# Reordering the heads of a memory attention, and three pieces of a gated recurrence's tail, in a two-layer kernel

### What is the reference?

```python
# end of the mixer: o is the recurrence's output, y_a a gated convolution
o = o * lax.rsqrt(jnp.mean(o * o, axis=-1, keepdims=True) + EPS)
o = o * hgrn_norm.reshape(HGRN_HEADS, HGRN_DV)
y_b = (o * jax.nn.silu(g)).reshape(bsz, seq, HGRN_WIDTH)
x = x + jnp.einsum('bsm,md->bsd', jnp.concatenate([y_a, y_b], axis=-1), w_out)

def memory_cross_attention(h, m, w_q, w_kv, w_o):      # 4 heads of 256
    q = jnp.einsum('bsd,de->bse', h, w_q).reshape(bsz, seq, XATTN_HEADS, XATTN_HEAD_DIM)
    k, v = jnp.split(jnp.einsum('bmd,de->bme', m, w_kv), 2, axis=-1)
    ...
    s = jnp.einsum('bshd,bmhd->bhsm', q, k) * (XATTN_HEAD_DIM ** -0.5)
    p = jax.nn.softmax(s, axis=-1)
    o = jnp.einsum('bhsm,bmhd->bshd', p, v).reshape(bsz, seq, D_MODEL)
    return jnp.einsum('bse,ed->bsd', o, w_o)
```

### What does the change do?

On TensorE the scores, turns and weighted sums become functions of the head and are called interleaved, with the scores of head 0 between query units 2 and 3. ScalarE and VectorE get their pieces in a matching order. Two banks change places in the rotation behind the attention. In the mixer's tail VectorE takes state step 15 ahead of filler part 14, and filler parts 15 and 16 ahead of the gate's product of the second half.

```diff
--- before.py
+++ after.py
@@ -706,19 +706,17 @@
 
 
             proj_turned("q", 2, XTT, "ev_a")
-            for j in range(1, 4):
-                for c in range(2):
-                    proj_t("q", j, c, 8, 128, XTT, "ev_a")
-            e.wait_ge(s["ev_a"], READ_AT["q", 3])
-            for h in range(4):
+            def scores(h):
                 b = take(("xs", h))
+                e.wait_ge(s["ev_a"], READ_AT["q", h])
                 for i in range(2):
                     for c in range(2):
                         m = e.matmul(banks[b][:, i * 256:(i + 1) * 256], QX[:, 2 * h + c, i * 128:(i + 1) * 128],
                                      KM[:, 2 * h + c, :], start=c == 0, stop=c == 1)
                 full["xs", h] = done(m)
                 freed[b] = ("xs_e", h + 1)
-            for h in range(4):
+
+            def turn_shares(h):
                 b = take(("xt", h))
                 e.wait_ge(s["xs_p"], h + 1)
                 for mt in range(2):
@@ -726,7 +724,8 @@
                         m = e.transpose(banks[b][:, mt * 256 + i * 128:mt * 256 + (i + 1) * 128], PX[:, 2 * h + i, mt * 128:(mt + 1) * 128], ident)
                 full["xt", h] = done(m)
                 freed[b] = ("xt_d" if h % 2 else "xt_a", h // 2 + 1)
-            for h in range(4):
+
+            def weigh(h):
                 b = take(("xo", h))
                 e.wait_ge(s["xt_d" if h % 2 else "xt_a"], h // 2 + 1)
                 for dc in range(2):
@@ -735,6 +734,24 @@
                                      PT[:, mt, h, :], start=mt == 0, stop=mt == 1)
                 full["xo", h] = done(m)
                 freed[b] = ("xo_c", h + 1)
+
+            for j in range(1, 4):
+                for c in range(2):
+                    proj_t("q", j, c, 8, 128, XTT, "ev_a")
+                if j == 2:
+                    scores(0)
+            scores(1)
+            scores(2)
+            turn_shares(0)
+            scores(3)
+            turn_shares(1)
+            weigh(0)
+            turn_shares(2)
+            weigh(1)
+            turn_shares(3)
+            weigh(2)
+            weigh(3)
+            rotation[0][3], rotation[0][4] = rotation[0][4], rotation[0][3]
 
             def o_lhs(k, i):
                 if k % 2 == 0 and i == 0:
@@ -1420,19 +1437,29 @@
 
             high_and_square(2, 2, 0)
             e.dma_start(MOE, moe).then_inc(s["l_g"], 16)
-            for j in range(4):
-                ahead(("q", j))
-                copy_out(("q", j), QX[pair(j)])
-            for h in range(4):
+            def weights_of(h):
                 e.wait_ge(s["xs_mx"], h + 1)
                 for i in range(2):
                     a = 2 * h + i
                     m = e.activation(PX[:, a, :], banks[bank_at["xs", h]][:, i * 256:(i + 1) * 256], ACT.Exp, scale=xsc[:, i:i + 1],
                                      bias=xmx[:, a:a + 1], accum_out=xsm[:, a:a + 1])
                 m.then_inc(s["xs_e"], 1)
-            for h in (0, 2):
+
+            def turned_shares(h):
                 e.wait_ge(s["pe_done"], full["xt", h])
                 e.activation(PT[:, :, h, :], banks[bank_at["xt", h]][:, :].rearrange("p (m t) -> p m t", m=2), ACT.Copy).then_inc(s["xt_a"], 1)
+
+            for j in range(3):
+                ahead(("q", j))
+                copy_out(("q", j), QX[pair(j)])
+            ahead(("q", 3))
+            weights_of(0)
+            copy_out(("q", 3), QX[pair(3)])
+            weights_of(1)
+            turned_shares(0)
+            weights_of(2)
+            weights_of(3)
+            turned_shares(2)
             for h in range(4):
                 e.wait_ge(s["pe_done"], full["xo", h])
                 e.activation(OT[pair(h)].f, banks[bank_at["xo", h]][:, :].rearrange("p (c t) -> p c t", c=2), ACT.Copy).then_inc(s["xo_c"], 1)
@@ -2110,7 +2137,7 @@
                         m = e.scalar_tensor_tensor(out=dst[:, h, :], in0=SR[(j - 1) % 4][:, h, :], scalar=EB[:, h, 16 * (j - 1) + 15:16 * (j - 1) + 16],
                                                    in1=banks[b][:, h * 128:(h + 1) * 128], op0=ALU.mult, op1=ALU.add)
                     m.then_inc(s["hs_s"], 1)
-                if j < 15:
+                if j < 14:
                     fill_mix(j)
                 if j == 8:
                     gate_half(0)
@@ -2123,9 +2150,10 @@
                     scale_half(0)
                 if j == 12:
                     low_of_half(0)
-            gate_half(1)
+            fill_mix(14)
             fill_mix(15)
             fill_mix(16)
+            gate_half(1)
             mean_of_half(1)
             scale_half(1)
             low_of_half(1)
@@ -2156,14 +2184,21 @@
                     m = e.tensor_scalar(PX[:, 2 * h + i, :], PX[:, 2 * h + i, :], xri[:, 2 * h + i:2 * h + i + 1], None, ALU.mult)
                 m.then_inc(s["xs_p"], 1)
 
-            most(0)
-            for h in range(1, 4):
-                most(h)
-                shares(h - 1)
-            shares(3)
-            for h in (1, 3):
+            def turned_shares(h):
                 e.wait_ge(s["pe_done"], full["xt", h])
                 e.tensor_copy(PT[:, :, h, :], banks[bank_at["xt", h]][:, :].rearrange("p (m t) -> p m t", m=2)).then_inc(s["xt_d"], 1)
+
+            most(0)
+            ahead(("q", 3))
+            shares(0)
+            most(1)
+            most(2)
+            shares(1)
+            shares(2)
+            most(3)
+            turned_shares(1)
+            shares(3)
+            turned_shares(3)
             for h in range(4):
                 e.wait_ge(s["xo_h"], h + 1)
                 low_of(OT[pair(h)], OTH[pair(h)]).then_inc(s["xo"], 1)
```

### What did one profiled run look like?

The page is one execution under the profiler, slowest core; times in us unless marked ns, Lnnn a source line. Parts: engine busy times, 40 slices in busy tenths (PEclk is TensorE's granted clock), DMA queues, the critical chain, the costliest instruction groups (busy, mean ns, idle before and its releaser), DMA issues.

```text
span 1212.5 us, 18552 instructions
## 1 busy us (share of the span) xinstructions
PE 1187.2 (98%) x7712; PEld 1048.3 (86%) x7712; DVE 897.4 (74%) x950; ACT 724.7 (60%) x842; POOL 120.6 (10%) x137
## 2 busy tenths in 40 slices
PE   8999999999999999999999999999999999999998
PEld 6978997978888887888878879999899998989897
DVE  5897686557878888788888788678757865755554
ACT  5855224455777676776767455677877734544432
POOL 0100000000000000000000200038723410000000
PEclk8999999999999999999999999999999999999999
DMA  7434234525789899898997356432335456555552
GB/s 276 174 139 139 105 112 159 183 81 228 296 317 366 293 369 343 316 348 312 369 339 296 140 201 217 174 101 92 101 126 174 138 150 208 174 183 200 191 192 105
DMA packets 38611, 255.42 MB, mean 211 GB/s; under 512 B 4240, under 2 KB 6672, under 8 KB 10752
## 3 DMA queue, kind: packets, MB, share of 16 engines
q1 hardware_dynamic: 34800, 247.64, 56.5%
q10 hardware_dynamic: 3728, 6.61, 1.6%
HBM read 253.15 MB, written 1.08 MB: 210 GB/s over the span
## 4 chain that ended last, share of the span: by engine, by line
PE 78%; DVE 9%; ACT 6%; issue 4%; POOL 1%; DMA 1%; DVEq 0%; ACTq 0%
PE bank L446 21%; PE bank L448 21%; PE bank L447 21%; DVE r L1824 4%; ACT r L1253 3%; PE bank L456 2%; PE bank L885 1%; PE bank L618 1%; PE bank L1117 1%; POOL f L2686 1%; DMA f<-in_weights 1%; PE bank L678 1%; PE bank L717 1%; PE bank L497 1%; PE bank L849 1%
## 5 line engine op out<-in xcount | busy, mean ns | idle before, releaser
L446 PE MATMUL bank<-r,r 128*128 128x512 f32 (+6 forms) x1952 | 648.8, 332 | 10.1 <-DVE r L1824 7.2
L1824 DVE TENSOR_TENSOR r<-f,r 128x2048 fp32r<-128x2048 f32 (+2 forms) x239 | 540.6, 2267 | 142.2 <-ACT r L1253 141.8
L448 PE MATMUL bank<-r,r 128*128 128x512 f32 (+6 forms) x1952 | 638.6, 327 | 0.0
L447 PE MATMUL bank<-r,r 128*128 128x512 f32 (+6 forms) x1952 | 637.0, 326 | 0.0
L1253 ACT ACTIVATE r<-f 128x2048 fp32r<-128x2048 f32 (+2 forms) x239 | 451.2, 1890 | 158.9 <-PE bank L448 147.0
L446 PEld LDWEIGHTS bank<-r,r 128*128 128x128 f32 (+5 forms) x1952 | 360.8, 185 | 55.0 <-issue 14.8
L447 PEld LDWEIGHTS bank<-r,r 128*128 128x128 f32 (+5 forms) x1952 | 361.0, 185 | 34.9 <-issue 1.0
L448 PEld LDWEIGHTS bank<-r,r 128*128 128x128 f32 (+5 forms) x1952 | 361.1, 185 | 34.3
L1833 DVE TENSOR_TENSOR r<-f,r 128x512 fp32r<-128x512 f32 (+3 forms) x68 | 51.2, 766 | 34.4 <-ACT r L1790 11.2
L2686 POOL TENSOR_SCALAR f<-f,f 128x128 f32<-128x128 f32 (+1 forms) x64 | 64.2, 1019 | 42.9 <-DVE f L2470 42.9
L2649 POOL TENSOR_SCALAR f<-f 128x1 f32<-128x1 f32 x2 | 0.6, 291 | 389.2 <-ACT f L1264 389.2
(11 more groups left out here) (327 smaller groups left out, 1000.1 us busy)
## 6 DMA issues: line engine op xcount, KB each, us to landing
f<-in_weights SPq DMA_DIRECT2D x216, 1024.0 KB, 4.8
f<-in_weights SPq DMA_DIRECT2D x12, 896.0 KB, 4.5
f<-in_weights SPq DMA_DIRECT2D x8, 672.0 KB, 4.6
f<-in_weights SPq DMA_DIRECT2D x4, 882.0 KB, 5.4
f<-bias_table ACTq DMA_DIRECT2D x1, 2048.0 KB, 13.6
f<-in_mem ACTq DMA_DIRECT2D x1, 1024.0 KB, 5.0
out<-f ACTq DMA_DIRECT2D x3, 256.0 KB, 2.0
f<-in_moe ACTq DMA_DIRECT2D x1, 647.0 KB, 4.6
```

The lines of the kernel that those rows point to most:

```text
L446: e.matmul(o, lh.r, rh.r, start=start, stop=False)
L447: e.matmul(o, lh.r, rl.r, start=False, stop=False)
L448: return e.matmul(o, ll.r, rh.r, start=False, stop=stop)
L1824: e.tensor_tensor(slot_of(n).r, slot_of(n).f, high_of(n).r.bitcast(F32), ALU.subtract).then_inc(s["w_lo"], 1)
```

### How long did it take before?

| | before |
|---|---|
| time, median of 3 runs | 1215.73 us (1213.35 to 1217.47) |
| profiled execution: its own time / its span | 1214.28 us / 1212.5 us |
| TensorE busy | 1187.2 us, 98% |
| VectorE busy | 897.4 us, 74% |
| ScalarE busy | 724.7 us, 60% |
| mean DMA rate | 211 GB/s |
| mean granted TensorE clock | 0.996 of full |
| chain that ended last, share of TensorE | 78% |

### What was predicted before the run?

The prediction took TensorE, busy 98% of the span, to bound the kernel. Attention's 2.4 us plus the mixer's tail's 0.5 us made 2.9 us saved, or 1212.8 us, with a range of 1209.2 to 1216.0 us.

### Faster or slower?

About level: a run takes 0.37% less time than it did.

| | before | after |
|---|---|---|
| median, 7 runs each | 1215.73 us | 1212.30 us |
| range | 1213.35 to 1219.05 us | 1208.61 to 1213.01 us |
| ratio | | 0.9963, 95% interval 0.9949 to 0.9976 |
| profiled execution: its own time / span | 1214.28 / 1212.5 us | 1213.01 / 1211.2 us |
| TensorE busy | 1187.2 us | 1187.5 us |

The account below looks back on a forecast made before the run.

Parts of the forecast that it names:

- TensorE bounds the kernel, its work stays, only its idle time can come back: Whole kernel: TensorE is busy 98% of the span, so only its idle time in the two touched places can return.
- The attention returns 2.4 us: Attention: nearly all of TensorE's idle 0.7 us ahead of the first scores and 1.7 us among the turns comes back.
- The strongest way to the other side: Gate's product delays the tail's chain, turns wait on VectorE's longer list, the attention returns nothing: about 1217.5 us.
- The scores of head 0 ahead of query unit 3 and two heads' scores hide the copy and the softmax: Attention: early scores, a quarter of 7.19 us, and two heads' scores hide the copy; sums or scores stand between turns.
- In the mixer's tail the wait for state step 15 goes, the last filler moves up by 1.1 us, and 0.5 us comes through: Mixer's tail: the 1.48 us wait goes; of 2.06 us idle only 0.5 us is gained, the rest waits for unit 2.
- Moving the step gives the 1.1 us, and moving the gate's product only costs 0.6 us of it: Mixer's tail: the early step brings the last filler up about 1.1 us; the gate's product costs the chain about 0.6 us.

### Why was the prediction right in its sum, and where it was not in a step?

The main cause of the measured gain is the attention: interleaving its heads' scores, turns and sums took TensorE's waits out of it, 2.74 of 3.19 us. From ScalarE's copy of query unit 2 to the first row of the product with `w_o` the kernel took 23.60 us before and 20.86 us after. With this part of the change alone it took 20.87 us there, and the whole kernel took 0.9977 of the time before (0.9963 to 0.9990). The prediction was 1212.8 us, and 1212.3 us was measured.

- **TensorE bounds the kernel, its work stays, only its idle time can come back.** Right: it was busy 1187.2 us before and 1187.5 us after.
- **The attention returns 2.4 us.** The mechanism was right, the term a little small: 2.74 us. The 2.4 us were the idle time alone, and a wait costs more than that, since rows of an unbroken stream overlap. In the kernel before the last two turns began 249.59 and 250.95 us:

```profile
249.59 0.63 PE L726 MATMUL bank<-f,f 128*128 128x128 f32 x4 [0.92 <-DVE f L2156]
250.95 0.63 PE L726 MATMUL bank<-f,f 128*128 128x128 f32 x4 [0.73 <-DVE f L2156]
```

From one start to the next are 1.36 us, of which 0.73 us were idle. In the kernel after a turn's row is 0.60 us long too, yet the next piece starts 0.44 us behind its start. So that wait cost 0.92 us. Counted in this way the wait for the query copy and the two among the turns cost 2.9 us; slower rows of query unit 3 in the trace after (0.118 us apart, not 0.114 us) took 0.2 us back.
- **The strongest way to the other side: finer interleaving makes each turn wait on VectorE's longer list.** It did not come: no turn waits in the kernel after.
- **The scores of head 0 ahead of query unit 3 and two heads' scores hide the copy and the softmax.** Right, but the early scores are the smaller part. With the scores of head 0 put back behind the queries, in one execution, the attention took 21.72 us and had no wait for the copy, so the early scores are worth 0.86 us and the interleaving itself 1.88 us.
- **In the mixer's tail the wait for state step 15 goes, the last filler moves up by 1.1 us, and 0.5 us comes through.** The sizes were right: VectorE's last convolution product came 1.05 us earlier after state step 13 (10.92 against 11.97 us), the output product 1.04 us, its third unit only 0.45 us. The rest returned as a wait of 0.79 us for that unit's low part.
- **Moving the step gives the 1.1 us, and moving the gate's product only costs 0.6 us of it.** This step failed. The price itself is there: from VectorE's last convolution product to the low part of the third unit it is 10.57 us, and was 9.96 us, which is 0.61 us more. But the gate's product stood ahead of the last fillers before, and held them back there, as the timeline of the kernel before shows, where line 2072 is the gate's product and line 1392 ScalarE's squares:

```profile
187.66 0.69 DVE L2072 TENSOR_TENSOR f<-bank,f 128x512 f32<-128x512 f32 x1 [1.79 <-ACT f L1392]
188.27 2.28 DVE L1824 TENSOR_TENSOR r<-f,r 128x2048 fp32r<-128x2048 f32 x1
```

VectorE stood idle 1.79 us for the squares, and a split of weights and the last convolution product waited behind the gate's product. The runs separate the two moves, all from state step 13:

| us | last convolution product | low part of the third unit | its first row |
|---|---|---|---|
| kernel before | 11.97 | 21.93 | 24.28 |
| step early, gate's product left in its place | 11.99 | 21.95 | not comparable |
| step left in its place, gate's product late | 11.37 | 21.95 | 24.29 |
| both (the kernel after) | 10.92 | 21.49 | 23.83 |

The early step alone moved the last convolution product not at all, and the late gate's product alone moved it 0.60 us, which its new place took back. The 0.45 us need both moves: the early step lets TensorE finish the last filler in time, and the late gate's product lets VectorE read it. With the step early, moving the gate's product is worth 21.95 - 21.49 = 0.46 us, and is no cost. So that 1.1 - 0.6 came out near 0.45 us is luck in part: the 1.1 us was credited to the step, yet the step alone gives none of it and the gate's product alone 0.60 us. The two single moves rest on one execution each.

The Trainium skill, in "Perfetto Trace Analysis", section "Optimization Strategies", advises that when the matmul engine is idle waiting for others, the engines that block it are to be improved so that it keeps going. In the attention keeping it going paid: the waits of 0.7 and 1.7 us went, and 2.74 us came back. But here no blocking engine was made faster; only the order of work changed.

One thing stays open. The times can't resolve the tail's share: with the tail alone the ratio was 0.9996 (0.9983 to 1.0010). Its 0.45 us rests on the marks within the traces, which agree within 0.01 us at the third unit between the kernel after and the one with the tail alone. In the execution with the tail alone that lead was lost again before the product with `w_o`, through slower rows of the query projections whose cause is not shown; in the kernel after it was kept.

### What carries over to other kernels?

When the bounding engine waits for a softmax, give it the next head's scores or the last head's sums, and count a wait from one row's start to the next, not by its idle time. When an operation is moved along an in-order engine, look first at what it waited for in its old place and at what stood behind it. Here, with the step early, the gate's product waited 1.60 us in its old place; moving it brought the work behind it forward by 1.07 us (11.99 to 10.92 us), and its new place took 0.61 us. An earlier start of a product is worth only what its later operands allow: here 0.45 of 1.04 us.

### What did the runs show of the hardware?

TensorE's granted clock fell in one execution and not in two others with nearly the same idle time before it. In the kernel with the attention's part alone TensorE waited 1.55 us for state step 15 and worked on; in the stretch behind, the clock was 0.57 of full. The columns are stretch, its length, busy time of TensorE matmul, TensorE load, VectorE, ScalarE and GpSimd, granted clock, DMA share and GB/s:

```profile
186.00:190.00 4.00, 4.00 (x21) 3.88 (x20) 3.00 (x3) 0.04 (x1) 0.00 (x0) 0.57 0.00 0
```

Its single rows of TensorE show the change from one row to the next:

```profile
186.04 0.28 PE L446 MATMUL bank<-r,r 128*128 128x256 f32 x1
186.16 0.38 PE L447 MATMUL bank<-r,r 128*128 128x256 f32 x1
186.33 0.41 PE L448 MATMUL bank<-r,r 128*128 128x256 f32 x1
186.54 0.41 PE L446 MATMUL bank<-r,r 128*128 128x256 f32 x1
```

Rows followed each other 0.12 us apart and then 0.21 us apart, from the full level of 2.4 GHz to that of 1.2 GHz. In the kernel before, which waited 1.48 us at the same place, the clock stayed at 1.00, and so it did with only the step put back (1.56 us of wait). The kernel before:

```profile
186.00:190.00 4.00, 4.00 (x33) 3.94 (x34) 2.34 (x2) 0.60 (x1) 0.00 (x0) 1.00 0.00 0
```

The execution with the attention alone lost about 1.0 us there: the low part of the third unit began 22.95 us after state step 13, not 21.93. The Trainium skill, in "TensorE: Matmul & The Clock Gate", section "What's actually happening", says that a gate switches the array's clock between these two levels by how busy the engine has been; the spacing of the rows agrees with two levels. The clock fell also in the kernel with only the gate's product put back, behind its wait of 2.34 us: it was 0.61 of full from 190 to 194 us, and rows of 512 columns were 0.43 us apart and not 0.23 us.

Such changes of the clock also explain, as far as the rows show, why the two profiled spans differ by 1.3 us only. Stretches of the kernel before:

```profile
10.00:20.00 10.00, 6.24 (x34) 5.69 (x33) 9.09 (x15) 6.99 (x8) 0.24 (x1) 0.72 0.82 328
...
960.00:980.00 20.00, 16.85 (x141) 16.51 (x141) 18.93 (x17) 7.84 (x7) 8.81 (x5) 1.00 0.38 109
```

and of the kernel after:

```profile
10.00:20.00 10.00, 6.24 (x37) 5.69 (x36) 9.25 (x15) 7.55 (x8) 0.08 (x1) 0.83 0.80 325
...
960.00:980.00 20.00, 16.86 (x129) 16.52 (x128) 17.04 (x15) 7.31 (x6) 6.28 (x2) 0.91 0.36 104
```

At the product with `w_o` the execution after was 4.17 us ahead (253.96 against 258.13 us): 1.0 us from the start, where its clock was higher, and 3.19 us from the change. Near 896 us it was still 3.7 us ahead. Behind that the clock was lower from 960 to 980 us (0.91 against 1.00) and from 1200 us on (0.89 against 0.93), in code that the change does not touch, and most of the lead went. This pair of spans alone would have shown 1.3 of the 3.2 us.

A load of ScalarE's function table took 1.28 us, and the exponential began right behind it (load at 235.51, exponential at 236.81 us, in the kernel after). The Trainium skill, in "ScalarE: Activation LUTs", section "What ACT_TABLE_LOAD costs", gives 1283 ns for the load, which agrees, and some 1380 ns of drain beside it. In front of this load the engine's last instruction ran until 235.50 us, so no drain shows here, and the measurement decides. In the kernel before, the load (240.58 us, the instruction ahead ended at 240.57) ran under the first scores and cost nothing, as the exponential at 243.65 us had waited 1.78 us more for VectorE.
